# Feed-forward chunks whose matmuls visit their moving columns in other orders

## The edit

A table gives an order for eight of the steps. In them `columns` turns each moving operand and the PSUM output that belongs to it into the same reordered view. With a pair (a, c) the w columns are cut into a blocks, and the view takes c columns of the first block, c of the second and so on, then the next c of each. "swapped" takes the second half before the first, "back" runs from the last column to the first. Step 8 does its down projection with two matmuls of 256 columns in place of one of 512.

```diff
+    def columns(v, order):
+        if order is None:
+            return v
+        if order == "back":
+            return v[:, ::-1]
+        if order == "swapped":
+            return v.rearrange("p (a b) -> p a b", a=2)[:, ::-1]
+        a, c = order
+        return v.rearrange("p (a b c) -> p b a c", a=a, c=c)
+
+    def multiply_halves(pe, u, tiles, kt, last_kt):
+        pe.wait_ge(s_lo, u + 1)
+        for k in range(2):
+            for ah, al, t, bank in tiles:
+                a = slice(t * P, t * P + P)
+                for n, (act_part, w_part) in enumerate(((ah, whi), (ah, wlo), (al, whi))):
+                    for half in range(2):
+                        cs = slice(S * half, S * half + S)
+                        ins = nc.tensor.matmul(psum[:, bank, cs], act_part[:, kt + k, a], w_part[:, u % SPLITS, k, cs],
+                                               start=(kt + k == 0 and n == 0 and half == 0),
+                                               stop=(kt + k == last_kt and n == 2 and half == 1))
+        ins.then_inc(s_mm, 1)
...
     (multiply)
-                o = psum[:, bank, 0:w]
+                o = columns(psum[:, bank, 0:w], order)
-                h, lw = whi[:, u % SPLITS, k, 0:w], wlo[:, u % SPLITS, k, 0:w]
+                h, lw = (columns(v[:, u % SPLITS, k, 0:w], order) for v in (whi, wlo))
...
     (multiply_turned)
-                o = psum[:, bank + f // 2, f % 2 * S:(f % 2 + 1) * S]
+                o = columns(psum[:, bank + f // 2, f % 2 * S:(f % 2 + 1) * S], order)
+                th, tl = (columns(v[:, kt + k], order) for v in (mh, ml))
-                nc.tensor.matmul(o, h, mh[:, kt + k], start=(kt + k == 0 and f % 2 == 0), stop=False)
-                nc.tensor.matmul(o, lw, mh[:, kt + k], start=False, stop=False)
-                ins = nc.tensor.matmul(o, h, ml[:, kt + k], start=False, stop=(kt + k == KT - 1 and f % 2 == 1))
+                nc.tensor.matmul(o, h, th, start=(kt + k == 0 and f % 2 == 0), stop=False)
+                nc.tensor.matmul(o, lw, th, start=False, stop=False)
+                ins = nc.tensor.matmul(o, h, tl, start=False, stop=(kt + k == KT - 1 and f % 2 == 1))
...
+    ORDERS = {2: (2, 2), 3: (2, 4), 4: (2, 16), 5: (4, 4), 6: "swapped", 7: "back", 9: (2, 32), 10: (2, 64)}
...
     (hidden_down_pe)
+        if not H.fourier and c == 8:
+            multiply_halves(pe, unit["u"], [(oh, ol, t, bank + t) for t in range(TT)], 2 * (jj % 2), 3)
+            return
+        multiply(pe, order=None if H.fourier else ORDERS.get(c), ...
...
     (hidden_pe)
-                                (hfh, hfl) if H.fourier and j >= 8 else None)
+                                (hfh, hfl) if H.fourier and j >= 8 else None, None if H.fourier else ORDERS.get(c))
```

More of the change, by code:

```diff
@@ L208, in low, with multiply @@
                                 whi[:, u % SPLITS, 0:kn, 0:w].bitcast(F32), ALU.subtract).then_inc(s_lo, 1)
-    def multiply(pe, u, tiles, kt, last_kt, w=CW, kn=2, per=0, i=None, first_kt=0):
+    def columns(v, order):
[19 more added lines that the diff above has]
+        ins.then_inc(s_mm, 1)
+    def multiply(pe, u, tiles, kt, last_kt, w=CW, kn=2, per=0, i=None, first_kt=0, order=None):
         pe.wait_ge(s_lo, at(u + 1, per, i))
@@ L221, in multiply, with multiply_turned @@
         ins.then_inc(s_mm, 1)
-    def multiply_turned(pe, u, kt, bank, src=None):
+    def multiply_turned(pe, u, kt, bank, src=None, order=None):
         mh, ml = src or (hh, hl)
@@ L2068, in hidden_down_pe @@
         held = H.fourier and n >= 2
-        multiply(pe, tiles=[(oh, ol, t, bank + t) for t in range(TT)], kt=2 * (jj % 2),
+        if not H.fourier and c == 8:
+            multiply_halves(pe, unit["u"], [(oh, ol, t, bank + t) for t in range(TT)], 2 * (jj % 2), 3)
+            return
+        multiply(pe, order=None if H.fourier else ORDERS.get(c), tiles=[(oh, ol, t, bank + t) for t in range(TT)], kt=2 * (jj % 2),
                  first_kt=-1 if held and last else 0, last_kt=-1 if held and c == H.steps - 1 else 3, **unit)
```

## What the kernel has to compute

```python
h2 = _modulate(_rms(x, norm2_w[i]), shift2, scale2).astype(x.dtype)
ffn = (jax.nn.silu(h2 @ w_ffn_gate[i]) * (h2 @ w_ffn_up[i])) @ w_ffn_down[i]
x = x + gate2[:, None, :] * ffn
```

## Baseline

| what | value |
|---|---|
| time, median of two executions | 2443.3 us (2443.13 and 2443.47) |
| span of the profiled execution | 2445.5 us, 38231 instructions |
| PE busy (matmuls) | 2382.9 us, 15580 instructions |
| PEld busy (weight loads) | 2041.9 us, 15580 instructions |
| DVE busy | 1665.3 us |
| ACT busy | 1035.3 us |
| DMA | 589.19 MB, mean 241 GB/s |
| L231, L232, L233 (gate and up, 256 columns) `psum<-hh,whi` and so on, x2176 each | 280, 277, 276 ns mean |
| L218, L219, L220 (down, 512 columns) with `hidh` and `hidl`, x544 each | 397, 389, 389 ns mean |

### One profiled run, no edit

One profiled execution on the slowest core, in us unless ns is written; L12 is line 12 of the kernel. 1 busy time (PEld: TensorE's weight loads), 2 busy tenths in 40 slices (PEclk: granted clock), 3 DMA queues, 4 the chain that ended last, 5 costly groups with the idle time before them and its releaser, 6 DMA issues.

```text
span 2445.5 us, 38231 instructions
## 1 busy us (share of the span) xinstructions
PE 2382.9 (97%) x15580; PEld 2041.9 (83%) x15580; DVE 1665.3 (68%) x1909; ACT 1035.3 (42%) x1366; POOL 232.5 (10%) x204
## 2 busy tenths in 40 slices
PE   5999999999999999999999999999999999999996
PEld 1688776569888999888998888888789999999995
DVE  8755645456888888887678567555667576667558
ACT  2454864224333433343344455444534333334342
POOL 0139800011000000000020100000004100000000
PEclk7999999999999999999999999999999999999998
DMA  9944579997999999998554764334454566677652
GB/s 389 346 155 155 161 282 380 387 372 261 355 354 352 369 346 343 346 346 300 173 173 145 224 178 138 106 104 132 145 178 126 167 217 243 230 250 245 184 165 114
DMA packets 257855, 589.19 MB, mean 241 GB/s; under 512 B 22673, under 2 KB 30097, under 8 KB 256401
## 3 DMA queue, kind: packets, MB, share of 16 engines
q1 hardware_dynamic: 257680, 586.76, 69.3%
HBM read 584.59 MB, written 2.10 MB: 240 GB/s over the span
## 4 chain that ended last, share of the span: by engine, by line
PE 89%; DVE 4%; DMA 2%; ACT 2%; issue 1%; POOL 1%; SPq 0%; DVEq 0%; ACTq 0%
PE psum L218 13%; PE psum L220 13%; PE psum L219 13%; PE psum L231 12%; PE psum L233 12%; PE psum L232 12%; PE psum L301 3%; DMA start_slots<-in_w_ada 2%; PE psum L2719 1%; PE psum L2043 1%; DVE wlo L207 1%; PE psum L797 1%; PE psum L577 1%; PE psum L527 1%; PE psum L924 1%
## 5 line engine op out<-in xcount | busy, mean ns | idle before, releaser
L207 DVE TENSOR_TENSOR wlo<-raw,whi 128x1024 fp32r<-128x1024 f32 (+2 forms) x720 | 879.7, 1235 | 507.5 <-ACT whi L201 505.2
L201 ACT CAST whi<-raw 128x1024 fp32r<-128x1024 f32 (+2 forms) x720 | 736.1, 1029 | 933.6 <-PE psum L220 468.5
L231 PE MATMUL psum<-hh,whi 128*128 128x256 f32 x2176 | 608.9, 280 | 0.9 <-ACT powers L2595 0.5
L232 PE MATMUL psum<-hh,wlo 128*128 128x256 f32 x2176 | 601.7, 277 | 0.0
L233 PE MATMUL psum<-hl,whi 128*128 128x256 f32 x2176 | 601.6, 276 | 0.0
L231 PEld LDWEIGHTS psum<-hh,whi 128*128 128x128 f32 x2176 | 408.8, 188 | 2.3 <-ACT powers L2595 0.8
L232 PEld LDWEIGHTS psum<-hh,wlo 128*128 128x128 f32 x2176 | 408.9, 188 | 0.8 <-issue 0.5
L233 PEld LDWEIGHTS psum<-hl,whi 128*128 128x128 f32 x2176 | 408.7, 188 | 0.0
L218 PE MATMUL psum<-whi,hh 128*128 128x512 f32 (+1 forms) x720 | 290.3, 403 | 2.6 <-POOL hl L554 1.4
L220 PE MATMUL psum<-whi,hl 128*128 128x512 f32 (+1 forms) x720 | 280.9, 390 | 0.0
L219 PE MATMUL psum<-wlo,hh 128*128 128x512 f32 (+1 forms) x720 | 279.5, 388 | 0.0
(11 more groups left out here) (416 smaller groups left out, 3024.9 us busy)
## 6 DMA issues: line engine op xcount, KB each, us to landing
araw<-in_ada_w SPq DMA_DIRECT2D x132, 512.0 KB, 6.3
raw<-in_w_in_fourier SPq DMA_DIRECT2D x128, 512.0 KB, 4.1
raw<-in_w_ffn_gate SPq DMA_DIRECT2D x88, 512.0 KB, 9.5
raw<-in_w_ffn_up SPq DMA_DIRECT2D x88, 512.0 KB, 7.8
raw<-in_w_ffn_down SPq DMA_DIRECT2D x88, 512.0 KB, 10.7
raw<-in_w_in_attn SPq DMA_DIRECT2D x88, 512.0 KB, 4.4
araw<-in_w_ada SPq DMA_DIRECT2D x80, 512.0 KB, 6.8
start_slots<-in_w_ada SPq DMA_DIRECT2D x64, 512.0 KB, 8.1
```

The source lines that it names most:

```text
L201: nc.scalar.copy(whi[:, u % SPLITS, 0:kn, 0:w], raw[:, u % RING, 0:kn, 0:w]).then_inc(s_hi, 1)
L207: nc.vector.tensor_tensor(wlo[:, u % SPLITS, 0:kn, 0:w], raw[:, u % RING, 0:kn, 0:w], whi[:, u % SPLITS, 0:kn, 0:w].bitcast(F32), ALU.subt ...
L231: nc.tensor.matmul(o, h, mh[:, kt + k], start=(kt + k == 0 and f % 2 == 0), stop=False)
L232: nc.tensor.matmul(o, lw, mh[:, kt + k], start=False, stop=False)
```

## On the chip

The edit cost 2.6% of the run time.

The kernel became slower: 2507.5 us (2506.27 and 2508.64) against 2443.3 us, a ratio of 1.0262 with a 95% interval of 1.0245 to 1.028. That is 64 us more, and it lies outside the forecast range of 2437 to 2498 us.

The account below looks back on a forecast made before the run. TensorE was taken to bound the kernel; the reorders and chunk 8's halves each added 0, with perhaps one or two microseconds of new edges, giving 2444 us, between 2437 and 2498 us.

Parts of the forecast that it names:

- The 65 us per chunk: TensorE time of one chunk's 384 matmuls of 256 columns and 96 of 512; the eight chunks are 522 us.
- The swap of the two halves: Chunk 6's order, among the eight reordered chunks predicted to keep their start-to-start distance: 0 us.
- The cut of one 512-column matmul into two of 256: Chunk 8's down projection: 192 matmuls take 21.8 us against 21.9 us for 96, second weight loads hide: 0.
- the one or two microseconds of edges: Allowance on the whole change's sum of 0: perhaps one or two microseconds of new edges.
- The step that failed: In the eight reordered chunks, runs of at least two neighbouring columns are read and written at full pace: 0 us.
- The rival that was named: Chunks 2 and 7 stream at half pace, 65 us more each: 2573 us, one alone 2508; slower by over 2%: 0.20.
- The second form: Every interleaved order a tenth slower: the 522 us grow by 52, to 2495 us; no separate chance given.
- The cap on a gain: Feed-forward stretch: DMA engines busy 0.94 to 0.95, so cheaper matmuls could win only some 26 us or 1.1%.

## Review

### Why the prediction was wrong

**The main cause.** In these runs TensorE read the float32r moving columns (f32 in the profile) near full pace only where it took all four columns of an aligned group of four (16 bytes) in one visit. That is needed, but not always enough. Matmuls of 256 columns start 0.113 us apart when read straight. With runs of two columns from two halves in turn they start 0.168 us apart, and one of the eight reordered chunks, the one with such runs, lost 31 us of the 62 us that the trace shows. Another 28 us fell on the five chunks with runs of four to 32 columns or the backward order, 2 to 12 us in each, and 3 us on the chunk whose down projection is cut in halves, 1.1 of them from the halves. With the reads alone in the new orders the kernel took 2506.3 us against 2443.5, as slow as with the full change (2507.5); with the PSUM writes alone in the new orders it took 2445.1 us. So all but the 1.7 us of the cut matmuls is the reading side.

**That it is the group of four, and not the jumps,** is shown by four orders. Swapping the two pairs inside each four jumps as often as runs of two from two blocks do and took 0.113 us, the full pace. Even columns and then odd ones, with no jump but one, took 0.230 us. Runs of four that begin on a multiple of four took 0.127 us; the same runs shifted by two columns, so that each lies in two groups, took 0.170 us. Counted in visits to a group, every order of 256 columns with 64 visits (65 for a straight read from column 2) took 0.113 to 0.135 us and every one with about 128 took 0.168 to 0.233 us.

**What was right.** TensorE set the end in the whole stretch: busy all the time at a granted clock of 1.00, before and after, so whatever a matmul gained or lost went straight into the time. The 65 us per chunk was the right base: in the chunk with runs of two gate and up went from 43.5 to 64.4 us and the down projection from 24.8 to 34.7, which gives its 31 us. The swap of the two halves cost nothing, as forecast. The cut of one 512-column matmul into two of 256, put at 0 by taking 0.113 us for each half, cost 1.7 us in the trace when it was the only change left: the halves start 0.120 us apart, and the next chunk's first units are slower too. That is within the one or two microseconds of edges that the sum allowed.

**The step that failed** is the assumption that runs of at least two neighbouring columns are read and written at the full pace, one column per step, which put 0 us on the eight chunks. For the writes it held. For the reads it failed in two ways. Runs of two cost 1.5 times the pace. And runs of four and more, which should have been free if only whole groups counted, cost too: 7 us for runs of four from two blocks and 12 from four blocks, 4 us for runs of 16, some 2 to 3 for runs of 32, and nothing that can be seen for runs of 64. No row that the prediction reads has a matmul whose moving columns jump in this way at a known price, so the zero was not read from the profile but supposed, and the range was too narrow for a supposition.

**The rival that was named,** runs of two and the backward order at half pace, 65 us each, had the right suspect and the wrong sizes: runs of two took 31 us and the backward order 2.2 us. Its figure for one of the two alone, 2508 us, meets the measured 2507.5 by luck: half of the loss came from orders and edges that it left at nothing. The second form, every interleaved order a tenth slower and 52 us in all, came near in the sum (2495 us) by mixing one large and several small costs.

**The cap on a gain,** the transfers busy 0.94 to 0.95 of the stretch, never came into play. In the slowest chunk the DMA share fell to 0.86 in gate and up and 0.52 in the down projection. That transfers were not the cause is shown by runs of two placed in a later chunk with a DMA share of 0.37: the matmuls started 0.169 us apart all the same.

**The pages.** The Trainium skill, in SBUF — State Buffer, section "Door 1: The DMA port swizzle", says that SBUF is read in lines of 16 bytes. By the unit of four float32 columns the traces agree: 0.127 us on the boundary, 0.170 us across it. The same note holds that two hits in a line are enough for the full pace, and that one may stride up to four float32 for free. The traces don't agree: the even columns, with two hits in a row in each line, took 0.230 us against 0.113. It also says that non-contiguous PSUM patterns slow matmuls a great deal; with runs of two and more, and with the backward order, in the PSUM output alone the kernel took 1.0007 times the time before (0.9997 to 1.0016). There the measurement decides.

**What stays open.** No run tells whether the even columns' 0.230 us comes from the second visit or from their step of two. The traces don't say why runs of two from two blocks take 0.168 us but from four or eight blocks 0.227 and 0.233, nor why whole groups read with jumps cost up to 0.022 us more per matmul. The backward order took 0.118 us, but straight reads have that distance too in some places (below), so its 2.2 us may be no price of its reads. No run varied the distance of the jumps by itself.

### What to carry to other kernels

The moving operand of a float32 matmul should be laid out so that each aligned group of four columns is read whole and in one visit; an interleaved, even-odd or shifted read can cost the matmul twice its time or more (2.4 times in the worst case here, 512 columns in runs of two from eight blocks), and it shows as a larger distance between starts, with no idle time anywhere. If columns have to be permuted and PSUM can be written in runs of two or more, write them in the new order rather than read them so: that was free here. Before calling an access pattern free, look for a row that has it at a known price; without one, widen the range or measure a single loop step.

### What else the runs showed of the hardware

- Straight reads have a second, slightly slower level: 0.118 us from start to start and 281 ns each, where 0.113 us and 276 ns are the rule. It lasts for whole units of 24 matmuls. A backward chunk is followed by it: the next chunk's gate and up have no order, yet they started 0.118 us apart in all four kernels whose chunk 7 reads backwards, over all 384 matmuls, and 0.113 us apart in the kernel before and in the three others without backward reads, also where chunk 7 had (8, 4). The view of line L266 in the kernel with the even columns and "back", in chunk 4, in chunk 8 and in the first six units of chunk 9, which has no order either:

```profile
L266 PE MATMUL psum<-hh,wlo x124: 276/276/276, 821.0 to 862.8; 128*128 128x256 f32 x124
...
L266 PE MATMUL psum<-hh,wlo x125: 281/281/281, 1166.9 to 1210.7; 128*128 128x256 f32 x125
...
L266 PE MATMUL psum<-hh,wlo x47: 281/281/281, 1240.3 to 1256.5; 128*128 128x256 f32 x47
```

  From the seventh unit of chunk 9 on it is 276 ns again. But backward reads aren't the only way into this level. With the halves as the only change left, the first six units of chunk 9 have it too, and the kernel before shows it in chunk 10, between the small transposes there:

```profile
L258 PE MATMUL psum<-hh,wlo x48: 281/281/281, 1143.1 to 1159.7; 128*128 128x256 f32 x48
```

```profile
L232 PE MATMUL psum<-hh,wlo x15: 281/281/281, 1231.1 to 1236.1; 128*128 128x256 f32 x15
```

  What sets the level and what ends it is open.
- The order of the pairs within a group of four is free (0.113 us), but a straight read that starts two columns into a group took 0.120 us, although it touches only one group more.
- Two matmuls of 256 columns in place of one of 512 make the two chunks concerned 1.7 us longer for 96 such cuts: 1.1 us in their own chunk, 0.6 us in the next.
